# Final norm in pairs of token tiles, down chunks and short chunks spread, V scaled by one VectorE instruction

### Which function is being tuned?

```python
h = rms_norm(x, norm_mix_g); z = h @ w_in
# B: 8 heads of 64
c = cumsum(log_sigmoid(f_logit))
s = q @ k.T * scale + c[t] - c[s]            # s <= t
out_b = softmax(s) @ v
x = x + concat(out_a, out_b) @ w_out
a = rms_norm(x, norm_ffn_g) @ w_up            # 1024 -> 2 x 2816
a = causal_depthwise_conv(a, width=3) + b_conv
g, val = split(a, 2)
x = x + (silu(g) * val) @ w_down              # 2816 -> 1024
out = rms_norm(x, norm_final_g)
```

### What was edited?

1. V is scaled for both query halves by one VectorE instruction of 2 x 520 elements a partition; GpSimd no longer does any, and one semaphore stands for both.
2. The final norm of a segment is done for two token tiles at a time, after up chunks 7 and 17 of the next segment, and not for four after chunk 15. Stores and the load of x follow in halves.
3. The down chunks stand after up chunks 0, 3, 6, 9, 12, 15 and not 1, 3, 6, 8, 11, 13.
4. Short chunks get a rest of 1.5 matmuls in the plan, during which TensorE goes on with attention; the halo chunks of two up columns are joined in one.

```diff
-DN_MIX = {1: (1, 0), 3: (1, 1), 6: (2, 0), 8: (2, 1), 11: (3, 0), 13: (3, 1)}
-RS_AFTER = 15
+DN_MIX = {0: (1, 0), 3: (1, 1), 6: (2, 0), 9: (2, 1), 12: (3, 0), 15: (3, 1)}
+REST = 1.5
+OUT_AT = {9: 0, 10: 1, 19: 2, 20: 3}
+X_AT = {12: 0, 21: 1}
...
-            c.append((("OT", 0, n, 0), 2.2))
+            c.append((("OT", 0, n, 0), 2.2 + REST))
...
-                if i == 0:
-                    c.append((("AT", 0, j, 0), 2))
+                if i == 0 and j % 2 == 0:
+                    c.append((("AT", 0, j, 0), 4 + REST))
...
-                c += [(("T", i + 1, t, 0), 2.2) for t in range(4)]
+                c += [(("T", i + 1, t, 0), 2.2 + REST) for t in range(4)]
...
+                if (i, t) == (1, 0):
+                    a.wait_ge(s_ahalo, NCH // 2)
...
-                    if 0 < i < NS - 1 and x == RS_AFTER and y == 0:
+                    if 0 < i < NS - 1 and x == 16 and y == 1:
                         final_sq(i - 1, 3)
...
-                v.tensor_tensor(out=VP[0][n % NPR][:, :].rearrange("p (b c) -> p b c", b=8), in0=VR[n % NVR][:, :].rearrange("p (b c) -> p b c", b=8),
-                                in1=WG[m % 2][:, 0, kb:kb + 4, :].rearrange("p b e -> p (b e)").unsqueeze(2).to_broadcast([128, 8, 65]),
-                                op=ALU.mult).then_inc(s_vp[0], 1)
+                v.tensor_tensor(out=VP2[n % NPR][:].rearrange("p r (b c) -> p r b c", b=8),
+                                in0=VR[n % NVR][:, :].rearrange("p (b c) -> p b c", b=8).unsqueeze(1).to_broadcast([128, 2, 8, 65]),
+                                in1=WG[m % 2][:, :, kb:kb + 4, :].rearrange("p r b e -> p r (b e)").unsqueeze(3).to_broadcast([128, 2, 8, 65]),
+                                op=ALU.mult).then_inc(s_vp, 1)
...
-                        if 0 < i < NS - 1 and x == RS_AFTER:
-                            final_rs(i - 1)
-                            final(i - 1, 0)
-                            final(i - 1, 1)
-                        if 0 < i < NS - 1 and x == RS_AFTER + 1:
-                            final(i - 1, 2)
-                            final(i - 1, 3)
+                        if 0 < i < NS - 1 and x in (7, 17):
+                            final_rs(i - 1, x // 10 * 2, x // 10 * 2 + 2)
+                        if 0 < i < NS - 1 and x in (7, 8, 17, 18):
+                            final(i - 1, x // 10 * 2 + x % 10 - 7)
...
-            for s in range(-V_AHEAD, NST + 1):
-                if s + V_AHEAD in st.chunk_at:
-                    values(st.chunk_at[s + V_AHEAD])
+            for s in range(NST + 1):
...
-                                yield 0.275
+                                yield 0.275 + (REST if h == 3 and t == 1 else 0)
...
-                            yield 0.275
+                            yield 0.275 + (REST if k == 7 else 0)
...
-                                yield 0.125
+                                yield 0.125 + (REST if g == 3 and k == 7 else 0)
```

More of the change, by code:

```diff
@@ L132, in __init__ @@
         gap[len(c)] = 18
-        c += [(("T", 0, t, 0), 2.2) for t in range(4)] + [(("TH", 0, 0, 0), 1)]
+        c += [(("T", 0, t, 0), 2.2 + REST) for t in range(4)] + [(("TH", 0, 0, 0), 1)]
         for i in range(NS):
             for j in range(NCH):
-                if i == 0:
-                    c.append((("AT", 0, j, 0), 2))
+                if i == 0 and j % 2 == 0:
+                    c.append((("AT", 0, j, 0), 4 + REST))
                 c += [(("UP", i, j, a), 8) for a in range(2)]
@@ L143, in __init__ @@
                 if i + 2 < NS and j in OT_AFTER:
-                    c.append((("OT", i + 1, OT_AFTER.index(j), 0), 2.2))
+                    c.append((("OT", i + 1, OT_AFTER.index(j), 0), 2.2 + REST))
             if i + 1 < NS:
                 if i + 2 == NS:
-                    c += [(("OT", i + 1, n, 0), 2.2) for n in range(2)]
+                    c += [(("OT", i + 1, n, 0), 2.2 + REST) for n in range(2)]
                 for n in range(2):
@@ L304, in build_nc @@
         WG = [T("WG%d" % i, [128, 2, NB, 2], F32) for i in range(2)]
-        VP = [[T("VP%d_%d" % (r, i), [128, 4 * VW], BF16) for i in range(NPR)] for r in range(2)]
+        VP2 = [T("VP%d" % i, [128, 2, 4 * VW], BF16) for i in range(NPR)]
         PT = [T("PT%d" % i, [128, 2, SEG], BF16) for i in range(NPT)]
@@ L319, in build_nc @@
         ACTL = ([KR[i][:, :] for i in range(4)] + [VR[i][:, 0:SEG] for i in range(4)] + [QR[i][:, :] for i in range(3)]
-                + [VP[r][i][:, 0:SEG] for r in range(2) for i in range(3)] + [OB[0][:, t, :] for t in range(4)]
+                + [VP2[i][:, r, 0:SEG] for r in range(2) for i in range(3)] + [OB[0][:, t, :] for t in range(4)]
                 + [WG[0][:].rearrange("p r b e -> p (r b e)").bitcast(BF16)])
@@ L335, in build_nc @@
         TH = MASKH[:, :].bitcast(F32)
-        ATR = [T("ATR%d" % i, [128, 2, NT], F32) for i in range(2)]
+        ATR = [DUMPT[:, 128 * i:128 * i + 128].bitcast(F32) for i in range(2)]
         DMP = DUMPT[:, :]
@@ L374, in build_nc @@
         s_wgd, s_wg = S("wg_diff"), S("wg_ready")
-        s_vp = [S("vp_ready%d" % i) for i in range(2)]
+        s_vp = S("vp_ready")
         s_den, s_ob = S("den_ready"), S("ob_ready")
@@ L381, in build_nc @@
         s_wd, s_oain = S("wd_in"), S("oa_in")
-        s_x = [S("x_in%d" % i) for i in range(2)]
+        s_x = [[S("x_in%d_%d" % (i, h)) for h in range(2)] for i in range(2)]
         s_xh = S("xh_in")
@@ L390, in build_nc @@
         s_th, s_gt, s_actt = S("tanh_ready"), S("gate"), S("actt_ready")
-        s_out, s_ost = S("out_ready"), S("out_stored")
+        s_out, s_ost = S("out_ready"), [S("out_stored%d" % h) for h in range(2)]
         NEARLY, NCONST = 5, 10
@@ L565, in load_v @@
                 if n >= NVR:
-                    sp.wait_ge(s_vp[0], n - NVR + 1)
-                    sp.wait_ge(s_vp[1], n - NVR + 1)
+                    sp.wait_ge(s_vp, n - NVR + 1)
                 sp.dma_start(out=VR[n % NVR][:, :], in_=vsc[hp][:, kb * VW:(kb + 4) * VW]).then_inc(s_v[n % NVR], 16)
@@ L573, in load_q, with load_x @@
                 sp.dma_start(out=QR[m % NQR][:, :], in_=qsc[m % 4][:, (m // 4) * SEG:(m // 4 + 1) * SEG]).then_inc(s_q[m % NQR], 16)
-            def load_x(i):
+            def load_x(i, h):
                 if i >= 2:
-                    sp.wait_ge(s_ost, 16 * 4 * (i - 1))
+                    sp.wait_ge(s_ost[h], 16 * 2 * (i - 1))
                 elif i == 1:
                     sp.wait_ge(s_hbh, 1)
-                p = 2 * i + 1
-                sp.dma_start(out=X[i % 2][:], in_=x_d[p * SEG:(p + 1) * SEG, :].rearrange("(t p) f -> p t f", p=128)).then_inc(s_x[i % 2], 16)
+                r = (2 * i + 1) * SEG + h * 256
+                sp.dma_start(out=X[i % 2][:, 2 * h:2 * h + 2, :], in_=x_d[r:r + 256, :].rearrange("(t p) f -> p t f", p=128)).then_inc(s_x[i % 2][h], 16)
             def load_oa(i):
@@ L623, in sync_engine @@
             load_oa(0)
-            load_x(0)
+            load_x(0, 0)
+            load_x(0, 1)
             for i in range(8):
@@ L632, in store_out @@
                 r = i * SEG + t * 128
-                sp.dma_start(out=out_d[r:r + 128, :], in_=X[i % 2][:, t, :]).then_inc(s_ost, 16)
+                sp.dma_start(out=out_d[r:r + 128, :], in_=X[i % 2][:, t, :]).then_inc(s_ost[t // 2], 16)
             lin = 0
@@ L652, in sync_engine @@
                         load_oa(i + 1)
[L653 to L659, removed]
+                    if kind == "UP" and a in (9, 10) and b == 0 and i == 0:
+                        load_x(1, a - 9)
+                    if kind == "UP" and b == 0 and 0 < i < NS - 1 and a in OUT_AT:
+                        store_out(i - 1, OUT_AT[a])
+                    if kind == "UP" and b == 1 and 0 < i < NS - 1 and a in X_AT:
+                        load_x(i + 1, X_AT[a])
                 lin = upto
@@ L663, in sync_engine @@
                     store_out(i, t)
-            sp.wait_ge(s_ost, 16 * 4 * NS)
+            for h in range(2):
+                sp.wait_ge(s_ost[h], 16 * 2 * NS)
         def scalar_engine(a):
@@ L867, in linear @@
                     a.wait_ge(s_lf, c + 1)
-                    if x >= 2:
-                        a.wait_ge(s_ahalo, x - 1)
-                    a.copy(out=ATR[x % 2][:, :, :], in_=bank(b)[:, 0:2 * NT].rearrange("p (a t) -> p a t", a=2)).then_inc(e, 1)
+                    if x >= 4:
+                        a.wait_ge(s_ahalo, x // 2 - 1)
+                    if x == 0:
+                        n_dump()
+                    a.copy(out=ATR[x // 2 % 2], in_=bank(b)[:, 0:4 * NT]).then_inc(e, 1)
                 elif kind == "UP":
@@ L1161, in weights @@
                     last = st.steps[st.last[m - 2]][5]
-                    v.wait_ge(s_vp[0], last + 1)
-                    v.wait_ge(s_vp[1], last + 1)
+                    v.wait_ge(s_vp, last + 1)
                 v.memset(w[:, 0, 8 * i + 6:8 * i + 8, :], 0.0)
@@ L1213, in norm_back, with final_rs @@
```

(39 more changed lines are left out.)

2 lines of the change are left out of this document (1 added, 1 removed).

### What does the profiler show before the change?

How to read it: one execution, slowest core, us unless ns; L and a number is a source line. 1 busy time by engine, 2 the same in 40 slices (tenths; PEclk the granted TensorE clock), 3 DMA queues, 4 the chain that set the end, 5 groups by cost and what they waited for, 6 DMA issues and landing times.

```text
span 2544.8 us, 67437 instructions; the slowest of 8 cores (2532.5 to 2544.8 us)
## 1 busy us (share of the span) xinstructions
PE 2293.5 (90%) x21518; PEld 1122.6 (44%) x21518; DVE 1860.9 (73%) x3418; ACT 1807.4 (71%) x2428; POOL 596.1 (23%) x674
## 2 busy tenths in 40 slices
PE   5898999986879999988998999899899989998997
PEld 2444444445444444434444444444444444444443
DVE  5877777763479957795778677768776786778686
ACT  3566666623768778877887887788787877887462
POOL 1000000001222222322333343323323332332241
PEclk9999999987989999999999999999999999999999
DMA  9989998777334333352335334433343344334231
GB/s 261 266 216 255 265 270 282 219 241 252 95 99 145 114 95 122 99 165 93 118 108 177 96 112 124 166 90 115 126 146 107 97 136 134 118 106 153 84 100 67
DMA packets 233843, 383.94 MB, mean 151 GB/s; under 512 B 18704, under 2 KB 181008, under 8 KB 230304
## 3 DMA queue, kind: packets, MB, share of 16 engines
q1 hardware_dynamic: 233216, 379.04, 48.5%
q10 hardware_dynamic: 288, 0.59, 0.1%
HBM read 318.09 MB, written 61.47 MB: 149 GB/s over the span
## 4 chain that ended last, share of the span: by engine, by line
PE 60%; DVE 14%; issue 12%; ACT 5%; SPq 4%; DMA 3%; DVEq 1%; ACTq 0%; POOL 0%; POOLq 0%; PEldq 0%
PE PS L1736 18%; PE PS L1746 10%; PE PS L1650 10%; PE PS L1627 9%; PE PS L1694 4%; PE PS L1474 3%; ACT PT L920 3%; PE PS L1469 2%; DVE Y L1241 1%; SPq L459 1%; SPq L519 1%; DMA vsc<-VSTG 1%; DVE X L1222 1%; ACT AG L893 1%; DVE ACTT L1250 1%
## 5 line engine op out<-in xcount | busy, mean ns | idle before, releaser
L920 ACT ACTIVATE PT<-PS 128x1024 bf16<-128x1024 f32 (+3 forms) x1152 | 1078.6, 989 | 267.5 <-PE PS L1627 234.2
L1403 POOL TENSOR_TENSOR VP<-VR,WG 128x520 bf16<-128x520 bf16 x288 | 426.2, 1480 | 1446.4 <-PE PS L1650 889.3
L1736 PE MATMUL PS<-HT,WR 128*128 128x512 bf16 x2816 | 734.9, 384 | 29.4 <-ACT AG L893 19.3
L1650 PEld LDWEIGHTS PS<-VP,PT 128*128 128x128 bf16 x8832 | 384.0, 99 | 353.8 <-issue 225.1
L1650 PE MATMUL PS<-VP,PT 128*128 128x65 bf16 x8832 | 469.5, 196 | 21.9 <-DVE OB L1198 21.0
L1627 PE MATMUL PS<-QR,KR 64*128 64x512 bf16 (+2 forms) x2304 | 364.8, 380 | 55.2 <-ACT PT L920 53.5
L1736 PEld LDWEIGHTS PS<-HT,WR 128*128 128x128 bf16 x2816 | 233.8, 98 | 219.1 <-issue 48.1
L1746 PE MATMUL PS<-WD,ACTT 128*128 128x512 bf16 x1232 | 319.2, 381 | 0.0
L1180 DVE TENSOR_TENSOR VP<-VR,WG 128x520 bf16<-128x520 bf16 x288 | 210.0, 733 | 136.4 <-PE PS L1650 134.6
L1277 DVE SCALAR_TENSOR_TENSOR Y<-AG,WC,Y 128x512 f32<-128x512 f32 x332 | 299.0, 905 | 0.0
L1263 DVE TENSOR_SCALAR Y<-AG,WC,BC 128x512 f32<-128x512 f32 x308 | 203.0, 685 | 114.8 <-ACT AG L893 114.5
(11 more groups left out here) (200 smaller groups left out, 2074.7 us busy)
## 6 DMA issues: line engine op xcount, KB each, us to landing
WR<-wusc SPq DMA_DIRECT2D x176, 512.0 KB, 3.6
VR<-vsc SPq DMA_DIRECT2D x288, 130.0 KB, 3.1
KR<-ksc SPq DMA_DIRECT2D x288, 128.0 KB, 3.2
XA<-x SPq DMA_DIRECT2D x15, 2048.0 KB, 15.0
WST<-w_up SPq DMA_DIRECT2D x44, 512.0 KB, 9.1
WR<-wosc SPq DMA_DIRECT2D x16, 1024.0 KB, 5.1
X<-x SPq DMA_DIRECT2D x8, 2048.0 KB, 10.7
out<-X SPq DMA_DIRECT2D x32, 512.0 KB, 2.8
```

Source lines behind the costliest of these rows:

```text
L920: a.activation(out=PT[s % NPT][:, :, d * 128:512], in_=sc[:, :, d * 128:512], func=AF.Exp).then_inc(s_exp, 1)
L1403: p.tensor_tensor(out=VP[1][n % NPR][:, :].rearrange("p (b c) -> p b c", b=8), in0=VR[n % NVR][:, :].rearrange("p (b c) -> p b c", b=8), i ...
L1650: r = pe.matmul(PSUM[:, o:o + 65], lhsT=PT[s % NPT][:, e, q * 128:(q + 1) * 128], rhs=VP[q // 2][n % NPR][:, (kb % 4) * VW + 65 * e:(kb % ...
L1736: r = pe.matmul(b, lhsT=WR[:, q % 4, k * 256 + y * 128:k * 256 + (y + 1) * 128], rhs=HT[:, k, :], start=(k == 0), stop=(k == 7))
```

### What were the times without the change?

| | before |
|---|---|
| time, median of 3 runs | 2545.42 us (2544.86 to 2626.37) |
| profiled execution, own time | 2546.45 us |
| its span | 2544.8 us |
| TensorE busy | 2293.5 us (90%) |
| VectorE busy | 1860.9 us (73%) |
| ScalarE busy | 1807.4 us (71%) |
| GpSimd busy | 596.1 us (23%) |

### What was expected?

TensorE was taken as the bound, with about 107 us idle from 800 to 2,400 us. Gains of 12 us (accumulator, exponential) and 6 us (transposes, halo, clock), less 3 us for the longer instruction, gave 2,530 us, range 2,502 to 2,556.

### Faster or slower?

New time over old: 0.998, so close to no change.

The changed kernel takes 2540.9 us against 2545.4 us, medians over 22 executions of each; the ratio of the times is 0.998, with a 95% interval of 0.9972 to 0.9988. It is faster by 0.2%: measurable, and small.

A forecast was written before the change was run, and what follows sets the result against it.

The forecast's parts named there:

- 3 us back for the longer instruction: VectorE's V scaling: the instruction twice as long was to cost TensorE 3 us of the gain.
- 1.25 us estimated: VectorE's V scaling: 2 x 520 elements in one instruction, between 0.733 and 1.466 us, adding 150 us to VectorE.
- 43 us "and somewhat more": VectorE's taps without GpSimd overlap: 332 x 0.13 = 43 us given back, somewhat more from other lines.
- still not the limit: VectorE's busy share: from 73% of the span to about 77% at most, so VectorE would not bound the kernel.
- cuts a burst: Final norm in two halves: it cuts a VectorE burst ahead of the accumulator's release; no size of its own.
- 12 us from TensorE's waits for the accumulator and the exponential: TensorE's waits of 21.0 us (accumulator) and 37.4 us (exponential), 800 to 2,400 us: about 12 us won.
- The rests, halo and transposes: TensorE's waits at transposes and halo copies, and its clock: about 6 us won.
- The ceiling: TensorE's matmuls unchanged: only about 107 us idle and the clock can be won; faster by over 2%: chance 0.08.

### Why was the prediction wrong?

The prediction was 2,530 us and the time 2540.9 us. It lay in the range of 2,502 to 2,556 us and within the 2% that was held likely, but the forecast gain of 15 us was over three times what came, 4.5 us. That the total was this near is luck: two of its terms were wrong by more than the total, with opposite signs.

**The main cause of the measured outcome.** Two effects of about the same size nearly cancel. Taking GpSimd's multiplications away makes VectorE's other instructions shorter, and so the attention stage (from the first to the last matmul of probabilities with V, two thirds of the time); the final norm in two halves, with its moved down chunks, costs TensorE more than the whole one. The V scaling without GpSimd, put into the kernel before by itself, shortens it by 0.59% (ratio 0.9941, 15 us; the attention stage 1724.7 to 1707.9 us), and with the rests (time in the plan, after short chunks, in which attention goes on) by 0.94% (0.9906, 24 us). The norm in pairs of tiles with its moved down chunks gives back 0.74% (19 us) of that: with it taken out of the changed kernel alone, the stage fell from 1718.1 to 1701.3 us. What is left is 0.2%.

**A step that failed: V scaled by VectorE, counted as "3 us back for the longer instruction".** The prediction counted the one longer instruction in place of two as a small cost. Its durations were right (1.25 us estimated, 1.237 measured) and it saw the relief too, but it sized it at 43 us "and somewhat more", where VectorE got back all but 20 of 145 us. The 43 us were right for the tap that it looked at, which fell by 42.0 us (299.0 to 257.0); it had not looked at the first tap, which fell by 44.6 (203.0 to 158.4). And it priced the outcome by VectorE's busy share, "still not the limit". That is the wrong ledger. VectorE works in a fixed order, and what counts is how late each tap, gate and accumulator comes, because ScalarE's tanh, and behind it the exponentials, stand in a queue for them. In the kernel before, a tap that met a GpSimd multiplication took up to 1.58 us instead of 0.74 (1,200 to 2,300 us), and on the slowest core the 107 of the last tap's 332 instructions that met one took 1,145 ns on average against 791 for the others. With GpSimd out, and nothing else changed, TensorE's wait for the exponential fell from 51 to 41 us and for the accumulator from 21 to 16 us, with VectorE no less busy. With the rests in, and GpSimd's multiplications put back into a buffer that nothing reads, the stage grew by 60 us (GpSimd was at them for 692 us, against 426 in the kernel before, so the size is not that of the kernel before); with VectorE's one instruction split in two it grew by 1.5 us.

**The step that cost the gain, with the wrong sign: the final norm in two halves "cuts a burst".** The prediction hoped for 12 us from TensorE's waits for the accumulator and the exponential, from this and the rests, without a size for each. In the changed kernel the two waits came to 72.4 us, where they had been 72.1 (mean of four cores): nothing was won there. The norm in halves doesn't cut a burst, it makes two. The reciprocal root is 12 small instructions that take 3.2 us for two tiles as for four, since each takes 0.27 us at either width. The kernel before with the norm in pairs and the moved down chunks alone lost 21.4 us of the stage. Its trace shows the burst after up chunk 7 stopping ScalarE's tanh for 4.6 us and TensorE for 3.7 us, after which four matmuls took 1.90 us in place of 1.02 and the granted clock was 0.57 over 8 us. Inside the change it is the same: against the kernel with the norm and the down chunks as before, the changed one loses 29.7 us just behind the first halves, wins 29.9 us where the whole burst stood, and loses 19.4 us behind the second halves; the whole stage is 16.8 us longer. The second half, close to the end of the stage, may be part of why what follows grew from 202.7 to 205.2 us: with it two up chunks earlier in that segment, and the down chunks as before there, it took 204.2.

**The rests, halo and transposes, counted at 6 us.** Right only beside the V scaling without GpSimd: there they took 6.6 us off the stage (1707.9 to 1701.3, one execution each). Put alone into the kernel before they cost 5.6 us. A gain that a prediction adds up part by part may depend on the part beside it; the three parts alone sum to +10.2 us of the stage and together gave -6.6.

**The ceiling held.** The number of matmuls was unchanged and TensorE was 90% busy before, and no variant came near 2%: the best measured here is 0.990.

**Left open.** What the moved down chunks cost apart from the norm in pairs isn't known: a kernel with these chunks moved and the norm whole and late lost 29 us of the stage, but most of it in a new wait for a late load of x. Why the rests cost time alone and win some beside the new V scaling isn't known either. That the waits for the accumulator rose to 38 us with the rests alone is measured, not explained.

### What carries over to other kernels?

Price work on a shared, in-order engine by whom it delays, not by the engine's busy share: VectorE was 73% busy here, and keeping GpSimd out of the way of its instructions took 16 us off TensorE's waits without making it less busy. When one of two engines may stretch the other's instructions, compare the mean of a group with its shortest (905 ns against 735 here) before giving the first one work; moving the work off it can win even though the other gets all of it. And don't split a burst whose cost goes by instructions and not by their width: here half the tiles took the same 3.2 us.

### What did the runs show of the hardware?

- GpSimd and VectorE delay each other in both directions, and where the timeline can be followed it looks as if they took turns. With the norm in pairs alone, a GpSimd multiplication started at 1523.31 us, while two taps of VectorE ran to 1523.90, and took 1.50 us where 1.05 is the shortest; the next tap started at 1523.81, and took 1.54 us instead of 0.74.
- GpSimd's copy of 2 elements a partition took 387 ns on average in the kernel before and 725 ns in the changed one, 846 ns with V scaled by VectorE and nothing else changed, though GpSimd did half as much; why the mean rose wasn't taken apart. VectorE waited 4 us in all for these copies, before and after.
- Even an instruction of VectorE on 2 elements a partition is caught: one in the chain of the norm's reciprocal root took 1.04 us instead of 0.16 while GpSimd multiplied, in the kernel with the norm in pairs.
- In the kernel with the norm in pairs a stop of 3.7 us cost TensorE more than 3.7 us: the granted clock of the following 8 us was 0.57.
